# Order of the responses and of their copies inside the blocks of an S5 stage

## The diff under test

In PE's program `responses(b + 2)` moves from behind `outputs(b)` to in front of it. In ScalarE's program the copies of these responses, and the building of the next block-diagonal table (`b_diagonal(b + 3)`), move from behind `tokens(b)` to in front of it. What is computed, and what is loaded and stored, stays as it was.

```diff
@@ PE
             for b in range(NB5):
                 if b + 1 < NB5:
                     inputs(b + 1)
+                if b + 2 < NB5:
+                    responses(b + 2)
                 outputs(b)
                 if b + 2 < NB5:
-                    responses(b + 2)
                     gate_rows(b + 2)
                 back(b)
@@ ScalarE
             for b in range(NB5):
+                if b + 2 < NB5:
+                    kfs(b + 2)
+                if b + 3 < NB5:
+                    b_diagonal(b + 3)
                 tokens(b)
                 if b + 2 < NB5:
                     decays(b + 2)
                     u_block(b + 2)
-                    kfs(b + 2)
-                if b + 3 < NB5:
-                    b_diagonal(b + 3)
-                if b + 2 < NB5:
                     gate_copy(b + 2)
                 back(b)
```

## The computation

```python
def step(h, u_chunk):
    bu = jnp.einsum('btgs,gps->btgp', u_chunk.astype(jnp.complex64), b_bar)
    a = jnp.broadcast_to(lam_bar, bu.shape)
    _, xs = lax.associative_scan(_ssm_combine, (a, bu), axis=1)
    xs = xs + powers[None] * h[:, None]
    y = jnp.einsum('btgp,gsp->btgs', xs, cmat).real
    return xs[:, -1], y
...
for direction in range(2):
    ...
    y_l, y_c = y_l + yl, y_c + yc
```

## Where the time went without the edit

| | us |
|---|---|
| time, median of 3 runs | 1820.68 (1819.55 to 1823.26) |
| profiled execution, its own time | 1816.69 |
| its span in the profile | 1814.7 |
| PE busy in the span | 1628.8 (90%) |
| VectorE busy | 634.1 (35%) |
| ScalarE busy | 411.8 (23%) |
| GpSimd busy | 626.4 (35%) |
| granted TensorE clock, mean | 0.959 of full speed |

### Its profile

How to read it: one execution, slowest core, us unless ns; L and a number is a source line. 1 busy time by engine, 2 the same in 40 slices (tenths; PEclk the granted TensorE clock), 3 DMA queues, 4 the chain that set the end, 5 groups by cost and what they waited for, 6 DMA issues and landing times.

```text
span 1814.7 us, 26957 instructions
## 1 busy us (share of the span) xinstructions
PE 1628.8 (90%) x10616; PEld 1212.6 (67%) x10616; DVE 634.1 (35%) x1224; ACT 411.8 (23%) x907; POOL 626.4 (35%) x614
## 2 busy tenths in 40 slices
PE   3889999999999949996878799999989997999997
PEld 3454455555544448875767688888878786888786
DVE  4772656655630061245766100001131113233301
ACT  1423332323310020024545300000121001244300
POOL 0014999999899999941111000000000000000000
PEclk9899999999999969998989899999999999999999
DMA  8949767886888857569998544544333341444441
GB/s 263 284 119 277 251 123 185 219 184 173 202 199 189 191 118 173 160 253 270 328 313 252 176 154 147 161 140 139 128 104 117 119 136 52 134 142 159 133 142 50
DMA packets 232013, 320.28 MB, mean 176 GB/s; under 512 B 30994, under 2 KB 201589, under 8 KB 227189
## 3 DMA queue, kind: packets, MB, share of 16 engines
q1 hardware_dynamic: 194496, 223.37, 38.9%
q0 software_dynamic: 34096, 86.96, 21.2%
q10 hardware_dynamic: 3333, 8.71, 1.3%
HBM read 266.67 MB, written 52.30 MB: 176 GB/s over the span
## 4 chain that ended last, share of the span: by engine, by line
PE 77%; DMA 9%; DVE 6%; ACT 4%; issue 3%; SPq 1%; POOL 0%; DVEq 0%; ACTq 0%; POOLq 0%; PEldq 0%
PE bank L842 36%; PE bank L1168 12%; PE bank L1040 6%; DMA arena<-s_responses 4%; DMA s_responses<-arena 2%; PE bank L909 2%; PE bank L1224 2%; PE bank L973 1%; PE bank L942 1%; PE bank L941 1%; PE bank L939 1%; PE bank L940 1%; PE bank L937 1%; PE bank L810 1%; PE bank L936 1%
## 5 line engine op out<-in xcount | busy, mean ns | idle before, releaser
L842 PE MATMUL bank<-ht,ring 128*128 128x256 f32 (+1 forms) x1408 | 364.8, 422 | 9.8 <-DVE ht L2168 9.0
L842 PEld LDWEIGHTS bank<-ht,ring 128*128 128x128 f32 x1408 | 270.4, 192 | 102.3 <-issue 70.1
L1168 PE MATMUL bank<-arena,ring 128*128 128x256 f32 x1024 | 222.9, 381 | 1.1 <-PEq L1159 1.1
L1168 PEld LDWEIGHTS bank<-arena,ring 128*128 128x128 f32 x1024 | 195.6, 191 | 28.0 <-issue 1.2
L842 PE MATMUL bank<-gate,ring 128*128 128x256 f32 (+1 forms) x640 | 194.9, 467 | 4.9 <-DVE gate L2221 3.4
L842 PEld LDWEIGHTS bank<-gate,ring 128*128 128x128 f32 x640 | 122.4, 192 | 76.8 <-issue 63.1
L1040 PE MATMUL bank<-ring,ht 128*128 128x256 f32 x512 | 113.8, 384 | 18.6 <-DVE ht L1817 18.6
L1040 PEld LDWEIGHTS bank<-ring,ht 128*128 128x128 f32 x512 | 98.3, 193 | 32.6 <-issue 18.9
L842 PE MATMUL bank<-arena,ring 128*128 128x256 f32 x480 | 107.8, 388 | 3.9 <-DVE arena L2283 3.9
L842 PEld LDWEIGHTS bank<-arena,ring 128*128 128x128 f32 x480 | 93.8, 196 | 17.8 <-DVE arena L2283 4.3
L2140 DVE SCALAR_TENSOR_TENSOR gate<-bank,col,gate 128x256 f32<-128x256 f32 x16 | 7.7, 481 | 198.0 <-ACT gate L1600 198.0
(11 more groups left out here) (366 smaller groups left out, 2434.1 us busy)
## 6 DMA issues: line engine op xcount, KB each, us to landing
ring<-in_s_w_glu SPq DMA_DIRECT2D x32, 1024.0 KB, 5.3
ring<-in_w_mod SPq DMA_DIRECT2D x24, 1024.0 KB, 8.8
ring<-in_w_up SPq DMA_DIRECT2D x22, 1024.0 KB, 5.1
arena<-s_b_rows POOLq DMA_DIRECT2D x32, 512.0 KB, 11.4
arena<-s_power_rows POOLq DMA_DIRECT2D x32, 512.0 KB, 11.6
s_b_powers<-arena POOLq DMA_DIRECT2D x32, 512.0 KB, 3.1
s_c_powers<-arena POOLq DMA_DIRECT2D x32, 512.0 KB, 5.3
ring<-in_s_w_in SPq DMA_DIRECT2D x16, 1024.0 KB, 7.8
```

The source lines that it names most:

```text
L842: mm = pe.matmul(psum[2 * (u % 2) + m][:, 0:mv.free_size()], ring[:, sl, k, m * P:(m + 1) * P], mv, start=(kg == 0 and k == 0), stop=(kg = ...
L1168: mm = pe.matmul(psum[4 * par + 2 * (s // 2) + m][:, 0:S], ring[:, sl, k, m * P:(m + 1) * P], yt[:, kg * 8 + k, :], start=(kg == 0 and k = ...
```

## A guess before measuring

The prediction took the S5 blocks to be bound by a round trip of every second block, 24.8 us for two blocks; 9 us at the start and 5 at the end gave 14 us less, 1807 us, range 1795 to 1818.

## Measured

About level: a run takes 0.46% less time than it did.

The changed kernel takes 1813.19 us (median of 8 runs, 1811.5 to 1819.82) against 1823.25 us before (8 runs beside it). The ratio is 0.9954, with a 95% interval of 0.9938 to 0.9969: faster by 0.46%, about 8.4 us by the ratio. Measured again later, beside the experiments, it took 1812.35 us at a ratio of 0.9955 (0.9940 to 0.9970).

A forecast was written before the change was run, and what follows sets the result against it.

The forecast's parts named there:

- That the middle stays nearly as it is, because the loads must pass: S5 stage, 850 to 899 us: DMA engines are full, so the period of about 12.4 us per block stays nearly unchanged.
- That the copies and the store leave the round trip, so that t0's read waits only for its buffer: S5 round trip: tokens, responses, copies and store leave it; 11.6 us per trip lie between outputs' end and read's start.
- That PE meets nothing else once its wait is shorter: PE in the S5 stage: the sum held no term for other stops of PE once it waits less for t0.
- The start, 9 us in the sum: From 814 to 850 us: queues moved 247 GB/s; at 327 the same bytes take 27 us, 9 us less.
- The end, 5 us: Stage end, loads run out: last read up to 11.6 us earlier, PE's 10.4 us per block lets 5 us through.
- The strongest way to slower, that the copies delay the tokens: S5 blocks: late response tables make copies delay tokens, 14 blocks at 1.4 us, say 1834 us; slower had chance 0.07.

## Afterwards

### Why the prediction was right or wrong

The forecast was 1807 us, range 1795 to 1818, faster. Measured were 1813.19 us, by the ratio 0.46% or 8.4 us under the kernel before, where 14 were forecast. Direction and range held. Two steps on the mechanism were wrong, one term of the sum was too large, and another came out in part for a reason that was not given.

**The main cause.** PE waits less for `t0`, the matrix that a block's outputs need, and loses about two thirds of that again in stops between its own matmuls, by all signs waits for its next instructions. In the stage the wait for `t0` fell from 40.8 us to 20.2 and, profiled a second time, to 16.3; the stops rose from 1.9 to 15.9 and 17.2. That leaves 6.6 and 9.2 us. By place the gain lies at the two ends. From the first block's outputs to the third's the kernel before takes 24.7 us, the changed one 20.2 and 21.0. From the fourteenth block's outputs to the next stage it is 27.6 against 23.7 and 22.9 us. The eleven blocks between take 136.5 us before, 139.7 and 137.8 after: there the wait for `t0` fell from 21.0 to 8.9 and 4.8 us, and the stops rose from 1.7 to 15.0 and 16.7. On the mean of the two profiles that is 4.1 us at the start and 4.3 at the end, less 2.3 in the middle: 6.1 us. The rest of the 8.4 isn't located in these profiles, which are of one execution each.

**That the middle stays nearly as it is, because the loads must pass: the size held, the reason is not shown.** From 850 to 899 us both kernels move 327 GB/s at a DMA share of 1.03 and 1.04, and the traffic does slow this part: with one table's loads cut from 1 MB to 32 KB in later blocks, the middle took 124.2 us in the changed kernel and 117.0 in the one before, and both ran some 21 us faster than the kernel before (ratios 0.9885 and 0.9887). But PE, which is busy, waiting for `t0` or stopped for nearly all of the middle, waits for none of these tables there. What the trace shows is waiting for `t0` exchanged for stops. And with the loads cut, at a DMA share of 0.86, the new order did not shorten the middle either. The Trainium skill, "DMA: Bandwidth & Descriptors", section "Specifications", puts a core's limit at the memory at about 358 GB/s. The 327 of a full stretch lie under it; over the 5 us from 844 us the kernel after moved 385 GB/s, so it is no ceiling for a short stretch.

**That the copies and the store leave the round trip, so that t0's read waits only for its buffer: wrong.** The responses, from which `t0` is made, are formed two blocks ahead of the outputs that need them, before and after. The change moves only the start of the trip: from the outputs' start to the copies of the responses it took 6.5 us (950.02 to 956.52), and now the copies run beside the outputs (copies from 896.1 to 897.5, outputs from 895.92 to 897.67). The store of the responses and the read of `t0` behind it stay in a row: GpSimd, which issues both, stood 135.0 us over 15 blocks waiting for the store to land, 88.2 us before. The store's landing went from 5.22 to 10.53 us in the trips read from the two chains, in median from 5.9 to 10.6 us, and took most of that back. When `t0` was read from older stored data, so that the store's landing no longer counted, PE's wait for `t0` in the changed kernel fell to the first block's alone (10.6 us), yet the stops rose to 26.2 us and the kernel took 1818.28 us, a ratio of 0.9991 to before. Why it did not even keep the gain is shown in part: from the fourteenth block's outputs to the next stage it took 28.9 us, with a stop of 4.2 us and 3.0 us of waiting for VectorE's scan in it.

**That PE meets nothing else once its wait is shorter: wrong, a term put at nothing.** PE also stops inside its matmul groups, where no semaphore is waited for, and these stops gave back 14.0 of the 20.6 us saved in the first profile. In PE's program they lie 126 or 127 matmuls apart, or a whole multiple of that, in all ten profiles, but for short ones of 0.3 to 0.5 us at the head of a block. Sixteen stops of over 1 us in three profiles all have a 16 KB transfer of the instruction queue inside them or in the 3 us ahead. No run took these transfers away, so that cause is read from the profiles and not tested by itself. By it, where PE waits for data anyway, such a transfer hides behind the wait; take the wait away, and PE meets the transfer. PE's new program with ScalarE's old one fits: the wait for `t0` stayed at 39.6 us, and the stops were 5.1. The sum of both waits is 42.7 us before, 36.1 after, and 36.8 with `t0`'s wait gone but for block 0. At one place the stop was 4.58 us with full traffic and 1.48 with the light one, between the same two matmuls. But the sum of the stops didn't shrink with light traffic (16.9 us).

**The start, 9 us in the sum: mis-sized, it was 4.1.** The term took it that the first 36 us could run at 327 GB/s. Their rate rose only from 247 to 267 GB/s. There was one wait of 4.49 us to remove, in front of the third block's outputs; without it that block follows at PE's own 9.5 us. The loads here are given out as the engines pass: from 805 to 860 us of the kernel before, SyncE's queue waited 37.5 us for PE and 8.5 for ScalarE. So room in the DMA engines was not enough to move the bytes sooner.

**The end, 5 us: the size held, 4.3, in part by luck.** The last read of `t0` was issued 7.3 us after the start of the fourteenth block's outputs, 14.6 us in the kernel before: 7.3 us sooner, where up to 11.6 were forecast. But only about 2.5 of the 4.3 us are waits saved. The other 1.7 are PE's own work, the responses of the last block, which the new order forms ahead of this part; the prediction had no such term.

**The strongest way to slower, that the copies delay the tokens: did not happen, but it is real.** PE's wait for the tokens, the outputs that ScalarE copies, is 4.7 us before and after. With only ScalarE's order changed, so that PE still forms the responses after the outputs, it was 16.8 us, and the kernel took 1824.31 us, ratio 1.0013. With only PE's order changed the ratio was 1.0002. The change needs both halves: PE's to have the responses ready, ScalarE's to use them.

### What to carry to other kernels

Before a wait is shortened, ask what else the waiting engine would meet if it ran on. Here PE had 20.6 us less to wait for data and 14.0 us more of stops, most likely the transfer of its own instructions in code of many short matmuls; so count both, before and after. To take something out of a round trip, follow it to its end: moving its start forward leaves all its transfers in a row, and here the store behind it landed in 10.6 us instead of 5.9. And when a stage is cut into parts to locate a gain, check that each part still holds the same work.

### What the runs showed of the hardware that was not expected

PE stands for 0.2 to 4.6 us between two matmuls of a group, by all signs because its next instructions have not come: 15.9 us in this stage of 184 us. The places are fixed, 126 or 127 matmuls apart with a weight load to each, beside an instruction queue that brings 16.4 KB about as often. So such stops can be told from waits for data by counting the matmuls between them, and by comparing kernels with the same PE program. The median landing of a 120 KB store went from 5.9 to 10.6 us by nothing but the order of the same transfers, at the same 307 and 308 GB/s.
